# Two value projections turned from token jobs into seven block products, with one order of units and a new deal of VectorE's steps

## The chip, the cores and the metric

One core of one Trainium2 chip runs the whole program. The metric is the device time of the program in microseconds (us). Everything is float32.

## The reference, cut to what matters

Two model blocks run one after the other on 256 tokens of width 1024. The first (16 meta tokens ahead, a mixer, a mixture of 64 experts) isn't touched. The second has two layers. A layer normalises its input and projects it into many parts, runs five branches of width 512 (stick-breaking attention `sb`, matrix memory `ml`, spatial gating `gm`, retention `rt`, attention to a memory `xa`), gates each, and merges them. The change concerns how `ml_v` and `rt_v` are projected:

```python
h = rms_norm_2(x, norm_pre)
proj = h @ w_in                      # 256 x 1024 times 1024 x (many parts of 512)
(sb_q, sb_k, sb_v, sb_z, ml_q, ml_k, ml_v, ml_o, ml_z, ml_i, ml_f,
 gm_u, gm_v, gm_z, rt_q, rt_k, rt_v, rt_z, xa_q, xa_z, gates) = jnp.split(proj, split_points, axis=-1)
...
h_ml = mlstm(heads(q_ml), heads(k_ml), heads(ml_v), ml_i + b_igate, ml_f + b_fgate)
y_ml = flat(head_norm(h_ml)) * jax.nn.sigmoid(ml_o)
...
y_rt = flat(head_norm(retention(rotary(heads(rt_q), positions), rotary(heads(rt_k), positions), heads(rt_v))))
...
ys = [y_sb * silu(sb_z), y_ml * silu(ml_z), y_gm * silu(gm_z), y_rt * silu(rt_z), y_xa * silu(xa_z)]
```

## The kernel before

**Units.** A projection of 512 columns is a unit: 2 MB of weights in one slot of a ring. Three slots (`RING2`) serve the 18 units of a layer in turn, so a unit's load waits for the last product of the unit three before it. The load of `gm_u` waits also for `in_turned`, the semaphore of the turned copy told of below. The loads are issued by SyncE in the order of `UNITS`.

**Seven products.** Most units are computed by a Strassen-Winograd scheme: operand and weights are cut into two by two blocks, and seven block products take the place of eight. A product is written (unit, n) here, n being 1 to 7 with the numbers of the code. It needs sums of weight blocks, which VectorE computes: two ahead of the unit (`first_sums`: one block in place, and `total`), and two more in place once products 1 and 2 have read the old blocks (`late_block`). Products 1, 6, 5 and 3 are copied out of PSUM by ScalarE as they grow in one bank, and 2, 5 and 4 are added to the copies by VectorE (`add_quarter`) out of another. The weights are the stationary operand (128x128 blocks) and 128 tokens move, so the result is transposed, features on partitions. `STEPS` lists the products of all units; units overlap, so that a unit's products 3 and 4 fall among the first ones of the next. TensorE, ScalarE and VectorE each take the list in pieces with `run(n)`, and what stands between those pieces is the rest of the layer, written out by hand. So each engine's order is fixed in the code.

**Token jobs.** The value units `ml_v` and `rt_v` (and `sb_v`, `gm_v`) need tokens on partitions. They are computed straight: two jobs (`t0`, `t1`, `on_tokens`), in each of which 128 tokens are stationary and all 512 columns move over 8 matmuls. ScalarE copies the result out; VectorE has no part but to subtract each head's mean (`centre_values`). Around such a unit the chain is cut: the unit before it ends first, and the next begins fresh (`FRESH`).

**The stretch of the change.** In a layer come, after stick-breaking attention: memory attention in 4 heads (its last head with the convolutions of `ml_q` and `ml_k` on VectorE), then the silu of both, then the 4 heads of matrix memory (`ml_weights`, then four steps that divide by the denominator), then retention. Retention needs `rt_q` and `rt_k` rotated by position: ScalarE issues, when `rt_k` is whole, a copy of both with the halves of the partitions turned (`in_turned`, line 1211), and VectorE then rotates them in 4 pieces of 3 instructions (lines 1610 to 1612). Behind that VectorE has the head scale of memory, the operand sums of the normalised input for the last two units (`x_sum`, read by `gm_u` and `gm_z`), the centring of `rt_v`, and the first retention weights (`rt_weights(0)`, line 1620), on which TensorE's first retention product (line 763) waits. After 4 retention heads comes the merge (line 906).

## Time and profile before

| | |
|---|---|
| time, median of 3 runs | 2171.55 us (2168.73 to 2171.88) |
| profiled execution, its own time | 2167.41 us |
| span of the profiled execution | 2165.6 us |
| TensorE (PE) busy | 1859.7 us, 86% |
| VectorE (DVE) busy | 1036.2 us, 48% |
| ScalarE (ACT) busy | 408.3 us, 19% |
| mean granted TensorE clock | 0.944 |

The first block takes the first 290 us or so, the experts up to about 1188 us; layer 1 of the second block follows, and layer 2 from about 1673 us to the end. Each float32 matmul of the program stands as two records in the trace. Records overlap at their ends, so the distance between start times tells more than their durations. SPq, ACTq are the engines' DMA issues.

### The profile page before, as it was taken

To read this page: it belongs to the slowest core of one execution; us is meant where nothing else is said; L and a number is where in the kernel's file an instruction comes from. 1 tells how busy PE (TensorE), PEld (TensorE's weight loads), DVE (VectorE), ACT (ScalarE), POOL (GpSimd) and SP (SyncE) were. 2 spreads that over 40 slices of the span, in tenths; PEclk is the share of its full clock that TensorE was granted. 3 is DMA by queue.
4 is the path that set the end of the run, shared out by engine and by line. 5 is a ranking of instruction groups with operands and counts; after the bars stand their busy time and mean duration, and the time that the engine had idled before them with its cause. 6 is when DMAs were issued, how large, how long until landed. Compare 5 with 4: busy or idle time off the path is not lost. (4 is left out here: it accounts for less than half of the span.)

```text
span 2165.6 us, 27491 instructions
## 1 busy us (share of the span) xinstructions
PE 1859.7 (86%) x11570; PEld 1163.1 (54%) x11570; DVE 1036.2 (48%) x1612; ACT 408.3 (19%) x787; POOL 0.2 (0%) x4
## 2 busy tenths in 40 slices
PE   8999976666767778766676999999999999999998
PEld 5687833333223333322232798974447798974445
DVE  7858522111112222221212668778663558778662
ACT  1123300000000000000000233323323233323322
POOL 0000000000000000000000000000000000000000
PEclk9999999988988888998879999999999999999999
DMA  7222899999999999999999443365433443464430
GB/s 315 78 78 103 327 432 430 434 428 432 430 431 431 432 429 432 429 433 429 433 430 410 170 147 127 144 235 204 162 148 117 141 156 122 148 242 189 175 136 20
DMA packets 32375, 595.02 MB, mean 275 GB/s; under 512 B 3966, under 2 KB 5248, under 8 KB 7560
## 3 DMA queue, kind: packets, MB, share of 16 engines
q1 hardware_dynamic: 30344, 584.31, 65.5%
q10 hardware_dynamic: 1920, 9.09, 1.3%
q8 instruction: 87, 1.43, 0.3%
q14 instruction: 24, 0.20, 0.0%
HBM read 590.22 MB, written 1.06 MB: 273 GB/s over the span
## 5 line engine op out<-in xcount | busy, mean ns | idle before, releaser
L2305 PE MATMUL ps<-ring,arena 128*32 128x512 f32 x2032 | 287.1, 717 | 169.6 <-DMA ring<-in_w_experts 160.9
L906 PE MATMUL ps<-ring,arena 128*128 128x512 f32 x656 | 286.4, 592 | 0.0
L2305 PEld LDWEIGHTS ps<-ring,arena 128*32 128x32 f32 x2032 | 72.9, 128 | 367.2 <-issue 233.0
L906 PEld LDWEIGHTS ps<-ring,arena 128*128 128x128 f32 x656 | 124.3, 190 | 155.0 <-issue 155.0
L2339 PE MATMUL ps<-ring,arena 128*32 128x256 f32 x2016 | 149.2, 446 | 51.6 <-DMA ring<-in_w_experts 50.2
L720 PE MATMUL ps<-arena,ring 128*128 128x128 f32 x1536 | 183.0, 275 | 0.9 <-ACT ring L1049 0.9
L720 PEld LDWEIGHTS ps<-arena,ring 128*128 128x128 f32 x1536 | 177.3, 192 | 3.2 <-issue 1.9
L2970 DVE COPY arena<-ps 128x256 f32<-128x256 f32 x64 | 27.2, 425 | 258.1 <-PE ps L2339 258.1
L720 PE MATMUL ps<-early,ring 128*128 128x128 f32 x1152 | 137.1, 275 | 0.0
L720 PEld LDWEIGHTS ps<-early,ring 128*128 128x128 f32 x1152 | 133.3, 192 | 1.2 <-issue 1.0
L2339 PEld LDWEIGHTS ps<-ring,arena 128*32 128x32 f32 x2016 | 70.0, 125 | 117.0 <-issue 71.9
L2960 DVE TENSOR_TENSOR arena<-arena,ps 128x512 f32<-128x512 f32 x16 | 11.0, 689 | 232.6 <-PE ps L2305 232.6
L1984 PE MATMUL ps<-arena,ring 128*128 128x272 f32 x448 | 107.0, 393 | 0.0
L2259 PE MATMUL ps<-arena 128*128 128x256 f32 x256 | 76.7, 423 | 34.9 <-DVE arena L2970 34.9
L1984 PEld LDWEIGHTS ps<-arena,ring 128*128 128x128 f32 x448 | 83.6, 189 | 22.9 <-issue 5.7
L2955 DVE TENSOR_SCALAR arena<-arena 128x512 f32<-128x512 f32 x16 | 6.9, 429 | 170.9 <-ACT arena L2522 170.9
L2259 PEld LDWEIGHTS ps<-arena 128*128 128x128 f32 x256 | 45.6, 199 | 74.8 <-DVE arena L2970 70.8
L2520 ACT COPY arena<-ps 128x256 f32<-128x256 f32 x16 | 6.0, 373 | 364.8 <-PE ps L2297 364.8
L2291 PE MATMUL ps<-arena 128*128 128x128 f32 x512 | 61.1, 277 | 12.8 <-DVE arena L2965 12.7
L2291 PEld LDWEIGHTS ps<-arena 128*128 128x128 f32 x512 | 58.4, 192 | 18.9 <-issue 14.2
L906 PE MATMUL ps<-early,arena 128*128 128x512 f32 x144 | 64.7, 592 | 0.0
L2531 ACT COPY arena<-ps 128x512 f32<-128x512 f32 x16 | 9.4, 587 | 276.7 <-PE ps L2327 276.7
(478 smaller groups left out, 2473.3 us busy)
## 6 DMA issues: line engine op xcount, KB each, us to landing
ring<-in_w_experts SPq DMA_DIRECT2D x88, 4096.0 KB, 23.4
ring<-in_w_layers SPq DMA_DIRECT2D x64, 2048.0 KB, 7.7
ring<-in_w_experts SPq DMA_DIRECT2D x13, 2048.0 KB, 11.8
ring<-in_w_first SPq DMA_DIRECT2D x9, 2048.0 KB, 8.2
early<-in_w_layers SPq DMA_DIRECT2D x6, 2048.0 KB, 8.3
arena<-in_w_mem SPq DMA_DIRECT2D x4, 2048.0 KB, 20.7
ring<-in_w_first SPq DMA_DIRECT2D x4, 512.0 KB, 5.7
early<-in_w_experts SPq DMA_DIRECT2D x1, 2048.0 KB, 25.6
```

Of the source, the lines that this page charges most:

```text
L720: last = pe.matmul(ps[:, bank, s * P:(s + 1) * P], lhs[:, s, k, :], rhs[:, k, :], start=(p in (1, 2, 7) and s == 0 and k == 0), stop=(s == ...
L906: last = pe.matmul(ps[:, bank, :], lhs[:, k, :], rhs[:, k, :], start=(first and k == 0), stop=(k == n - 1), skip_group_check=True)
L1984: last = pe.matmul(out, w[:, k, :], (gained if n < RAW else a)[:, k, :], start=(k == 0), stop=(k == KD - 1))
L2259: last = pe.matmul(ps[:, 4 + q, (k % 2) * SEQ:(k % 2 + 1) * SEQ], y_slot[:, k * P:(k + 1) * P], back, start=True, stop=True)
L2291: last = pe.matmul(ps[:, 4 + k // 4, (k % 4) * P:(k % 4 + 1) * P], xn[:, tt, k * P:(k + 1) * P], onehot[:, tt, :], start=(tt == 0), stop=( ...
L2305: last = pe.matmul(ps[CAP * e:CAP * (e + 1), v // 4, :], xg[:, (v % 4) * 2 + k, CAP * e:CAP * (e + 1)], w[:, k, e, :], start=(v % 4 == 0 a ...
L2339: last = pe.matmul(ps[CAP * e:CAP * (e + 1), 2 + q % 2, 0:SEQ], mid_t[:, c, CAP * e:CAP * (e + 1)], w[:, c, e, :], start=(c == 0), stop=(c ...
L2520: act.copy(back, ps[:, 7, 0:SEQ]).then_inc(sem("back"), 1)
L2531: act.copy(xr(mid_t), ps[:, 6, :]).then_inc(sem("mid_t"), 1)
L2955: mc.link(dve.tensor_scalar(gate_e, gate_e, 1.0, None, ALU.add))
L2960: dve.tensor_tensor(mid, gate_e, ps[:, 1, :], ALU.mult).then_inc(sem("mid"), 1)
L2970: dve.tensor_copy(y_slot[:, q * SEQ:(q + 1) * SEQ], ps[:, 2 + q % 2, 0:SEQ]).then_inc(sem("y_slot"), 1)
```

## The change

`ml_v` and `rt_v` leave the token jobs and enter the chain of seven products as all others. For them the operands change places: the token block is stationary, and 256 columns of weights move, so the result still has tokens on partitions. `rt_v` moves ahead of `rt_z`, so that all units follow one order, without cuts. Each of the chains' pieces on the three engines is dealt anew, and on VectorE several steps move: the centring of `ml_v` behind the silu products, the gate product of `ml_z` into the last head of memory, chain steps between the four pieces of the rotation, the centring of `rt_v` ahead of the chain steps there; on ScalarE the exponential of the gate `rt_z` goes from the first retention head to the second.

```diff
-CHAIN = ("sb_z", "sb_q", "sb_k", "xa_q", "xa_z", "ml_q", "ml_k", "ml_o", "ml_v", "ml_z", "rt_q", "rt_k", "rt_z", "rt_v", "gm_u", "gm_z")
+CHAIN = ("sb_z", "sb_q", "sb_k", "xa_q", "xa_z", "ml_q", "ml_k", "ml_o", "ml_v", "ml_z", "rt_q", "rt_k", "rt_v", "rt_z", "gm_u", "gm_z")
-ON_TOKENS = ("sb_v", "ml_v", "rt_v", "gm_v")
+ON_TOKENS = ("sb_v", "gm_v")
+VALUES = ("ml_v", "rt_v")
...
-        def quarter(v, p):
+        def quarter(name, p):
+            v = target[name]
+            if name in VALUES:
+                m, at = {1: (0, 0), 2: (0, 0), 3: (0, SEQ), 6: (1, 0), 4: (1, 0), 5: (1, SEQ)}[p]
+                return v[:, m, at:at + SEQ]
```

On TensorE:

```diff
-                    for s in range(2):
+                    if name in VALUES:
+                        for k in range(4):
+                            last = pe.matmul(ps[:, bank, 0:SEQ], rhs[:, k, :], lhs[:, :, k, :], start=(p in (1, 2, 7) and k == 0), stop=(k == 3), skip_group_check=True)
+                    for s in range(0 if name in VALUES else 2):
...
-                    run(2 if hd + 1 < NH else 1)
+                    run(2 if hd + 1 < NH else 4)
...
-                run(9)
+                run(11)
...
-                w("ml_vc", 2, 2)
                 w("xa_y", NH, NH)
                 for hd in range(NH):
                     run(2)
+                    if hd == 0:
+                        w("ml_vc", 2, 2)
...
                 head_var("mlh", 4)
-                run(4)
+                run(9)
```

On VectorE, in the last head of memory attention and behind it:

```diff
-                        convolve("ml_k", 1)
-                    run(2 if hd + 1 < NH else 1)
+                    run(2)
                     if hd == 3:
-                        convolve("ml_k", 2)
-                        convolve("ml_k", 3)
+                        for i in range(1, 4):
+                            convolve("ml_k", i)
...
-                run(2)
+                run(5)
                 w("ml_qke", 1, 1)
                 dve.tensor_scalar(wide_flat, wide_flat, 1e18, None, ALU.min).then_inc(sem("ml_qkm"), 1)
-                centre_values("ml_v", ml_v, ml_sum, "ml_vc")
                 run(3)
...
                 run(2)
-
+                centre_values("ml_v", ml_v, ml_sum, "ml_vc")
+                run(2)
                 gate_bound("ml_o")
```

On VectorE, in the heads of memory, the rotation and behind it:

```diff
+                    if hd == 3:
+                        gate_times("ml_z")
                     w("mo_ps", NH, hd + 1)
...
                 run(3)
-                gate_times("ml_z")
                 w("in_turned", 32, 32)
                 for i in range(4):
+                    if i:
+                        run((2, 1, 2)[i - 1])
...
                 operand_sums(an, x_sum, "x_s", (4, 0))
+                centre_values("rt_v", rt_v, rt_sum, "rt_vc")
                 run(4)
-                centre_values("rt_v", rt_v, rt_sum, "rt_vc")
```

In the new file the lines stand some lines earlier: VectorE's additions are line 1335 (1342 before), its weight sums lines 1308 and 1312 (`first_sums`), 1320 and 1322 (`late_block`) (1317, 1321, 1329, 1331 before), the convolutions 1481 and 1483 (1491, 1493), the memory attention product 1537 (1548).

VectorE, last head of memory attention from the second convolution of `ml_k` to the clamp ahead of the silu, before:

```order
L1491 TENSOR_SCALAR arena<-ring,arena 128x256
L1493 SCALAR_TENSOR_TENSOR arena<-ring,arena 128x256 x3
L1491 TENSOR_SCALAR arena<-ring,arena 128x256
L1493 SCALAR_TENSOR_TENSOR arena<-ring,arena 128x256 x3
L1491 TENSOR_SCALAR arena<-ring,arena 128x256
L1493 SCALAR_TENSOR_TENSOR arena<-ring,arena 128x256 x3
L1548 TENSOR_TENSOR arena<-arena,ps 128x256
L1342 TENSOR_TENSOR ring<-ps,ring 128x2x128
L1317 TENSOR_TENSOR ring<-ring 128x2x512
L1321 TENSOR_TENSOR arena<-ring 128x1024
L1559 TENSOR_SCALAR ring<-ring 128x2048
```

The same place after, with the addition of (ml_v, 2) and a sum ahead of it:

```order
L1335 TENSOR_TENSOR ring<-ps,ring 128x256
L1320 TENSOR_TENSOR ring<-ring,arena 128x2x512
L1481 TENSOR_SCALAR arena<-ring,arena 128x256
L1483 SCALAR_TENSOR_TENSOR arena<-ring,arena 128x256 x3
...
L1537 TENSOR_TENSOR arena<-arena,ps 128x256
L1322 TENSOR_TENSOR ring<-ring,arena 128x2x512
L1308 TENSOR_TENSOR ring<-ring 128x2x512
L1312 TENSOR_TENSOR arena<-ring 128x1024
L1335 TENSOR_TENSOR ring<-ps,ring 128x2x128
L1335 TENSOR_TENSOR ring<-ps,ring 128x256
L1548 TENSOR_SCALAR ring<-ring 128x2048
```

One addition and one sum now stand ahead of the three convolutions, and behind the attention product a sum and the two first sums of `ml_z` stand ahead of the addition of (ml_o, 4); before, that addition came right behind the attention product.

VectorE, from the last head of memory to the rotation, before (1593 to 1596 are the head's four steps, 1381 and 1382 the gate product of `ml_z`, 1610 to 1612 the rotation's first piece; the two additions on one row are (rt_k, 4) and (rt_z, 5)):

```order
L1593 SCALAR_TENSOR_TENSOR ring<-ps,ring 128x256
L1594 TENSOR_TENSOR ring<-ring,ps 128x256
L1595 RECIPROCAL ring<-ring 128x256
L1596 TENSOR_TENSOR arena<-ps,ring 128x256
L1331 TENSOR_TENSOR ring<-ring,arena 128x2x512
L1342 TENSOR_TENSOR arena<-ps,arena 128x2x128 x2
L1381 TENSOR_TENSOR arena<-arena,early 128x1024
L1382 TENSOR_TENSOR arena<-arena,ring 128x1024
L1610 TENSOR_TENSOR ring<-ring,arena 128x512
```

After (1371 and 1372 are the gate product, 1584 to 1587 the head's steps; the addition of 128x2x128 is (rt_k, 4)):

```order
L1371 TENSOR_TENSOR arena<-arena,early 128x1024
L1372 TENSOR_TENSOR arena<-arena,ring 128x1024
L1584 SCALAR_TENSOR_TENSOR ring<-ps,ring 128x256
L1585 TENSOR_TENSOR ring<-ring,ps 128x256
L1586 RECIPROCAL ring<-ring 128x256
L1587 TENSOR_TENSOR arena<-ps,ring 128x256
L1322 TENSOR_TENSOR ring<-ring,arena 128x2x512
L1308 TENSOR_TENSOR ring<-ring 128x2x512
L1312 TENSOR_TENSOR arena<-ring 128x1024
L1335 TENSOR_TENSOR arena<-ps,arena 128x2x128
L1335 TENSOR_TENSOR arena<-ps,arena 128x256
L1602 TENSOR_TENSOR ring<-ring,arena 128x512
```

The gate product went from behind the addition of (rt_k, 4) to ahead of the head's steps, and the first sums of `rt_z` came in ahead of that addition. Between the rotation's first piece and the first retention weights, the pieces of the chain now are, on the same engine:

```order
L1604 TENSOR_TENSOR arena<-arena,ring 128x512
L1335 TENSOR_TENSOR arena<-ps,arena 128x2x128
L1320 TENSOR_TENSOR ring<-ring,arena 128x2x512
...
L1322 TENSOR_TENSOR ring<-ring,arena 128x2x512
...
L1308 TENSOR_TENSOR ring<-ring 128x2x512
L1312 TENSOR_TENSOR arena<-ring 128x1024
L1335 TENSOR_TENSOR arena<-ps,arena 128x256
...
L1335 TENSOR_TENSOR arena<-ps,arena 128x2x128 x2
L1320 TENSOR_TENSOR ring<-ring,arena 128x2x512
L1612 TENSOR_TENSOR ring<-ps,arena 128x384
```

Before, one addition and the two first sums of `gm_u` stood there.

## Rows read from the trace of the kernel before

**Rows 1.** The page: engines' busy time, share of the span, instructions

```profile
PE 1859.7 (86%) x11570; PEld 1163.1 (54%) x11570; DVE 1036.2 (48%) x1612; ACT 408.3 (19%) x787; POOL 0.2 (0%) x4
```

**Rows 2.** Busy times by stretch, layer 1

```profile
core 0: us, PE busy (x) PEld busy (x) DVE busy (x) ACT busy (x) POOL busy (x), PEclk, DMA share, GB/s
1325.73:1430.38 104.65, 104.65 (x724) 85.90 (x723) 86.11 (x136) 30.62 (x55) 0.00 (x0) 1.00 0.49 177
```

**Rows 3.** TensorE's timeline, layer 1: start, us, what, count

```profile
1319.89 1.95 PE L720 MATMUL ps<-early,ring 128*128 128x128 f32 x16
1321.68 1.03 PE L839 MATMUL ps<-arena 128*128 128x256 f32 x4
1322.54 1.03 PE L805 MATMUL ps<-arena,ring 128*128 128x256 f32 x4
...
1346.39 7.03 PE L670 MATMUL ps<-ring,arena 128*128 128x512 f32 x16
1353.26 3.73 PE L720 MATMUL ps<-arena,ring 128*128 128x128 f32 x32
```

**Rows 4.** VectorE's timeline, layer 1, memory attention to silu; idle time in brackets

```profile
1327.18 0.43 DVE L1342 TENSOR_TENSOR ring<-ps,ring 128x256 f32<-128x256 f32 x1 [0.56 <-PE ps L720]
1329.16 0.17 DVE L1483 RECIPROCAL arena<-arena 128x2 f32<-128x2 f32 x1 [1.55 <-ACT arena L1141]
...
1346.96 0.42 DVE L1548 TENSOR_TENSOR arena<-arena,ps 128x256 f32<-128x256 f32 x1
1347.30 0.42 DVE L1342 TENSOR_TENSOR ring<-ps,ring 128x256 f32<-128x256 f32 x1
1347.63 1.22 DVE L1317 TENSOR_TENSOR ring<-ring 128x1024 f32<-128x1024 f32 x1
1348.88 1.23 DVE L1321 TENSOR_TENSOR arena<-ring 128x1024 f32<-128x1024 f32 x1
1350.03 1.22 DVE L1559 TENSOR_SCALAR ring<-ring 128x2048 f32<-128x2048 f32 x1
...
1354.08 0.69 DVE L1554 TENSOR_REDUCE ring<-ring 128x4 f32<-128x512 f32 x1 [1.51 <-ACT ring L1033]
...
1357.03 0.43 DVE L1342 TENSOR_TENSOR arena<-ps,arena 128x256 f32<-128x256 f32 x1 [1.54 <-PE ps L720]
```

**Rows 5.** VectorE's timeline, layer 1, heads of memory to first retention weights

```profile
1374.58 0.42 DVE L1593 SCALAR_TENSOR_TENSOR ring<-ps,ring 128x256 f32<-128x256 f32 x1
...
1399.00 0.42 DVE L1593 SCALAR_TENSOR_TENSOR ring<-ps,ring 128x256 f32<-128x256 f32 x1
...
1402.04 1.22 DVE L1331 TENSOR_TENSOR ring<-ring,arena 128x1024 f32<-128x1024 f32 x1
1404.25 0.42 DVE L1342 TENSOR_TENSOR arena<-ps,arena 128x256 f32<-128x256 f32 x1 [1.00 <-issue]
...
1408.59 1.22 DVE L1381 TENSOR_TENSOR arena<-arena,early 128x1024 f32<-128x1024 f32 x1
...
1411.73 0.69 DVE L1610 TENSOR_TENSOR ring<-ring,arena 128x512 f32<-128x512 f32 x1 [0.67 <-DMA ring<-arena]
...
1430.38 0.55 DVE L1620 TENSOR_TENSOR ring<-ps,arena 128x384 f32<-128x384 f32 x1
```

**Rows 6.** ScalarE's timeline, layer 1: the issue of the turned copy

```profile
1404.76 1.18 ACTq L1211 DMA_DIRECT2D ring<-arena  x2
```

**Rows 7.** TensorE's timeline, layer 1: first retention product, start of the merge

```profile
1431.47 0.60 PE L763 MATMUL ps<-ring,arena 128*128 128x256 f32 x2
...
1457.57 3.60 PE L906 MATMUL ps<-ring,arena 128*128 128x512 f32 x8
```

**Rows 8.** VectorE's timeline, layer 2: first retention weights

```profile
1915.72 0.55 DVE L1620 TENSOR_TENSOR ring<-ps,arena 128x384 f32<-128x384 f32 x1
```

**Rows 9.** Two bursts among the experts: TensorE's timeline, and the second's clock

```profile
427.52 3.64 PE L2305 MATMUL ps<-ring,arena 128*32 128x512 f32 x32 [3.26 <-DMA ring<-in_w_experts]
...
1034.77 6.21 PE L2305 MATMUL ps<-ring,arena 128*32 128x512 f32 x32 [4.29 <-DMA ring<-in_w_experts]
...
1034.80:1041.00 6.20, 6.18 (x32) 1.33 (x32) 0.88 (x2) 0.00 (x0) 0.00 (x0) 0.58 0.98 423
```

More of the change, by code:

```diff
@@ L88, in chain_steps @@
     for name in CHAIN:
-        if name in ON_TOKENS:
-            steps += [(name, "t0"), (last, 3), (last, 4), (name, "t1")]
-            last = None
-            continue
         steps += [(name, 1), (name, 2)] + ([(last, 3)] if last else []) + [(name, 6)] + ([(last, 4)] if last else []) + [(name, 7), (name, 5)]
@@ L98 @@
 STEPS = chain_steps()
-HALVED = [n for n in CHAIN if n not in ON_TOKENS]
-FRESH = [n for i, n in enumerate(CHAIN) if i == 0 or CHAIN[i - 1] in ON_TOKENS]
-PRODUCTS = [s for s in STEPS if s[0] in HALVED]
-COPIES = [s for s in PRODUCTS if s[1] in (1, 6, 5, 3)]
-ADDS = [s for s in PRODUCTS if s[1] in (2, 5, 4)]
-TOKEN_JOBS = [(n, i) for n in ("gm_v", "sb_v", "ml_v", "rt_v") for i in range(2)]
+HALVED = CHAIN
+COPIES = [s for s in STEPS if s[1] in (1, 6, 5, 3)]
+ADDS = [s for s in STEPS if s[1] in (2, 5, 4)]
+TOKEN_JOBS = [(n, i) for n in ("gm_v", "sb_v") for i in range(2)]
 GATES = ("sb_z", "xa_z", "ml_o", "ml_z", "rt_z", "gm_z")
@@ L509, in build_program @@
                   "ml_q": wide[:, 0:4, 3:3 + SEQ], "ml_k": wide[:, 4:8, 3:3 + SEQ], "ml_o": ml_o, "ml_z": y_all[:, 1],
-                  "rt_q": rt_q, "rt_k": rt_k, "rt_z": y_all[:, 3], "gm_u": gm_u, "gm_z": gm_zt}
+                  "rt_q": rt_q, "rt_k": rt_k, "rt_z": y_all[:, 3], "gm_u": gm_u, "gm_z": gm_zt,
+                  "ml_v": ml_v, "rt_v": rt_v}
         gate_at = {"sb_z": gate_tmp, "xa_z": gate_tmp, "ml_o": ml_o, "ml_z": gate_tmp, "rt_z": ml_o, "gm_z": gm_rows[:, 1:3, :]}
@@ L665, in on_tokens @@
                     t = unit_slot(u).rearrange("p (s k m) -> p s k m", s=4, k=KD)
-                    if name != "sb_v":
-                        before = HALVED[HALVED.index(CHAIN[CHAIN.index(name) + 1]) - 2]
-                        after_copy(pe, l, before, 3) if m == 0 else after_add(pe, l, before, 4)
                     for k in range(KD):
@@ L1055, in run @@
                     for name, p in itertools.islice(chain, n):
-                        if name in ON_TOKENS:
-                            m = ("t0", "t1").index(p)
-                            take(name, m, (ml_v if name == "ml_v" else rt_v)[:, m, :])
-                        else:
-                            halved(name, p)
+                        halved(name, p)
                 def gate_exp(name):
@@ L1349, in halved @@
                         add_quarter(name, p)
-                    onward = i + 1 < len(HALVED) and HALVED[i + 1] not in FRESH
+                    onward = i + 1 < len(HALVED)
                     if p == 2:
                         late_block(name, 1)
-                        if name in FRESH:
+                        if i == 0:
                             late_block(name, 2)
@@ L1549, in centre_values @@
                 def centre_values(name, v, sums, done):
+                    whole(dve, l, name)
                     for m in range(2):
-                        evacuated(dve, job(name, m))
                         heads = v[:, m, :].rearrange("p (h n) -> p h n", h=NH)
```

39 lines of the change are left out of this document (16 added, 23 removed).

## The prediction

> **What bounds the kernel now.** I read the page first, for the busy shares and the slices, then the busy times by stretch, then TensorE's and VectorE's timelines through layer 1 (of the second block), and last the same places of layer 2. TensorE is busy 86% of the span [rows 1], but the missing 14% lie elsewhere, in the experts' weight streaming. In the stretch that the change touches, from the last maximum of memory attention to the first retention weights, TensorE is busy 104.65 of 104.65 us at full clock, while VectorE has 86.11 us of work and so 18.5 us of idle time [rows 2]. The reader should see two things: every microsecond of TensorE work taken out here can come off the time, and VectorE, second to it, has little to give.
>
> **What TensorE saves.** A value projection now is two jobs of 16 matmul records of 512 columns. One job takes 6.87 us (1346.39 to 1353.26) [rows 3], a unit 13.74. Seven block products of 4 matmuls replace it, each 8 records of 256 columns. Four such records took 0.86 us (1321.68 to 1322.54) [rows 3], so a product takes 1.72 to 1.75 as the start times round; I take 1.74, and a unit 12.16. For bounds: the existing product of 16 records of 128 columns takes 1.79 (1319.89 to 1321.68) [rows 3], which would make it 12.5. The saving is 1.58 us a unit (1.2 at the other bound), 3.2 a layer, 6.3 in all. With TensorE the only bound the time would fall by that.
>
> **What VectorE gets.** Each value unit now needs the four weight sums and three additions out of PSUM. A sum is 1.15 to 1.25 us from start to start (1347.63, 1348.88, 1350.03), an addition 0.34 (1346.96, 1347.30, 1347.63) [rows 4]. That is 4.8 + 1.0 = 5.8 us a unit, 11.5 a layer, against 18.5 of idle time [rows 2]. ScalarE's two copies of 512 columns become four of 256; it is busy 30.62 of the 104.65 us [rows 2], so its idle time hides them, and if not, each would hold up one product by less than a microsecond. Since VectorE works its list in order, what counts is where those 11.5 us fall. I follow its list through layer 1 with the durations of before; I write (unit, n) for the n-th product.
>
> *Up to memory's first head.* The first two sums for ml_v (2.4 us) go ahead of the reciprocal at 1329.16, which had waited 1.55 us, with 0.56 more before the addition at 1327.18 [rows 4]: 0.2 to 0.3 is left over. Then come, up to the first head's first step at 1374.58 [rows 5], one addition and one sum ahead of the last three convolutions, one sum and two additions behind: 2 x 1.15 + 3 x 0.34 = 3.3. Of the waits there before, 1.51 at 1354.08 and 1.54 at 1357.03 [rows 4], some 1.3 stay: VectorE must still see (ml_z, 2) end and ScalarE finish the sigmoid. So the first head is late by 0.2 + 3.3 - 3.05 + 1.3, less 0.2 for the small wait for the head's own weights that the lag swallows: 1.5 us.
>
> On TensorE this stretch has a new stall. (ml_z, 2) waits for the addition of (ml_o, 4), which stands behind the three convolutions, a sum and the two first sums of ml_z. The last attention product of VectorE moves from 1346.96 [rows 4] by 0.2 + 0.34 + 1.15 to 1348.65; adding 0.34, 1.15, 2.4 and the addition's 0.42 it ends at 1353.0. TensorE began (ml_z, 1) at 1353.26 [rows 3]; without two jobs of 6.87, with five products of ml_v at 1.74 and with (ml_z, 1) itself at 1.79 it is there at 1350.0. It stands 3 us: nearly the savings of both units are gone at this one wait.
>
> *Through the heads.* In head 3 the two multiplications of ml_z's gate (1.22 at 1408.59 and its like) [rows 5] now stand ahead of the head's own steps. They were free before: they ran while the turned copy of rt_q and rt_k was in flight. So the last head's first step moves from 1399.00 [rows 5] by 1.5 + 2.45 - 0.15 to 1402.8. Behind it stand, before the addition that completes rt_k, the sum as before and now the two first sums of rt_z (2.4), while a wait of 1.00 disappears. The addition goes from 1404.25 [rows 5] to 1409.45, 5.2 late.
>
> *The turned copy.* ScalarE issues it when rt_k is whole, at 1404.76 [rows 6], and the rotation began at 1411.73, the last 0.67 us of that as a wait for it [rows 5]. Both shift by 5.2: the rotation begins at 1416.9. VectorE has done all else by 1410.1 and stands 6.8 us. That is the step that wastes most; the cover that it had is gone.
>
> *Rotation to retention.* From 1411.73 to the first retention weights at 1430.38 there were 18.65 us of unbroken work [rows 5]. Added are four additions in place of one (1.0) and three sums (3.45) for rt_z, rt_v and gm_u, 4.5 in all. The weights start at 1430.38 + 5.2 + 4.5 = 1440.1 and end at 1440.6, and TensorE's product on them, at 1431.47 before [rows 7], starts at 1440.7: 9.2 us later. Behind it stand the same twelve products and three heads as before, 26.1 us up to the merge at 1457.57 [rows 7], so the delay passes whole into the merge, where TensorE is again the bound.
>
> **The sum.** 9.2 us a layer. TensorE would reach that product at 1431.47 - 3.2 = 1428.3 unhindered, so it stands 12.4 us a layer: 3 at (ml_z, 2), some 4 at (gm_u, 1) and (gm_u, 2), whose weights load only after the turned copy and whose bank waits for an addition between rotations, 0.7 for the operand sums of x, the rest, 4.3 to 4.7, for the first retention weights. In layer 2 the same first weights began at 1915.72 [rows 8], 485.3 after layer 1's, by the same chain: 18.4 for both.
>
> **The clock.** In the layers it is 1.00. Among the experts the same 32 records took 3.64 us after TensorE had stood 3.26, but 6.21 after 4.29 [rows 9] (the levels are 1.2 and 2.4 GHz). The level is no longer full there: 0.58 on the mean of that burst [rows 9]. So the stall of 4.3 may cost 0 to 2.6 us more, the stall of 3 hardly any. Before the layers' stalls TensorE is dense, unlike in those rows; I take 1 a layer.
>
> The Trainium skill's "TensorE: Matmul & The Clock Gate" (Why this matters for your kernels) warns of exactly such gaps between bursts, after which the clock falls back. By it alone the full price would be due in each layer, 5.2 instead of 2.
>
> Together +20.4. On the profiled execution's own 2167.4 that is 2187.8; the runs' median, 2171.55, lies 4.1 above it and gives 2192. I say 2190. What a measurement of this kernel can tell from no change is about 0.2%, 4.3 us.
>
> **The rivals.**
> - *VectorE's idle time takes the work* (the other side). 11.5 us fit into 18.5, and TensorE's 6.3 come off: 2165. It decides if the first retention weights end by 1428.3 in layer 1. For it: the sums alone; the rotation is now interleaved with chain steps, which helps TensorE's products in between. Against: the 6.8 us behind the turned copy can't be filled, for nothing stands ahead of the rotation. 0.07, and 0.04 that it ends within 4 us of now.
> - *The transfer's wait is shorter or half filled.* If VectorE's lag at rt_k were absorbed (the gate's multiplications and the sums of rt_z meeting waits that I don't see), only the 4.5 behind the rotation less the old slack of 0.5 and the lag of 1.5 would stay: 3 to 5.5 a layer, 2178 to 2183. 0.14.
> - *The clock falls at both stalls of each layer.* 2 x 2.6 a layer on top of 9.2, less what VectorE's chain hides: 2198 to 2200. 0.08.
> - *The new products are no cheaper* (token blocks as weights, strided rows moving): then TensorE saves nothing, but it only stands shorter, since VectorE's list sets the time. Also 2190; inside my main case.
>
> My forecast, 14 to 24 us slower, has 0.67; its own range is 2184 to 2196. The range for 8 in 10 takes in most of the milder case and nearly all of the clock's: 2176 to 2199. Faster by over 0.2%: 0.07. Within: 0.05, a hundredth of it the mildest of the milder case. Slower: 0.88.
>
> **What the profile after would show.** Records of 256 columns for the values at 217 ns; TensorE idle ahead of (ml_z, 2) for about 3 us, released by VectorE's addition; VectorE idle about 6.8 us ahead of the first rotation, released by the transfer; the two gate multiplications ahead of the last head; TensorE idle 4 us ahead of the first retention product, released by the weights; the merge starting 9 us later in layer 1 and 18 in layer 2, and the time from first merge product to layer end unchanged. The forecast is wrong if VectorE passes these places with waits that swallow the added work, so that rt_k is whole by 1405.

## The result

The changed kernel takes 2191.14 us in the median (2190.13 to 2191.19), the kernel before, run beside it, 2171.72 (2168.73 to 2172.44). The ratio is 1.0091, with a 95% interval of 1.0071 to 1.011: slower by 0.9%, and forecast was 2190. A fourth execution of the changed kernel took 2758.38 us at a mean granted clock of 0.647 instead of 0.941 to 0.943, a slow state that no comparison here rests on; the median counts it, and without it is 2191.09. Run again on another chip it took 2190.24 against 2169.85, ratio 1.0097 (1.0082 to 1.0113).

The page of the changed kernel, answering [rows 1], and its chain of what ended last, by engine:

```profile
PE 1862.0 (85%) x11666; PEld 1187.9 (54%) x11666; DVE 1057.9 (48%) x1640; ACT 408.6 (19%) x795; POOL 0.2 (0%) x4
...
PE 38%; DVE 6%; issue 1%; DMA 1%; ACT 0%; ACTq 0%; DVEq 0%
```

TensorE has 6.3 us less to do at full clock and is yet busy 2.3 us longer, so it ran more of its work at a lower clock; some 5 of these 8.6 us are found in the two layers below, and where the rest lies isn't shown. The chain, which held 0% of VectorE before, now runs through VectorE for 6% of the span.

TensorE's timeline of the changed kernel, answering [rows 3] and [rows 7]: first product of each layer, a value product and its successor, in layer 1 each wait over 0.5 us, in layer 2 the two longest, and the first merge product.

```profile
1189.39 10.97 PE L731 MATMUL ps<-ring 128*128 128x512 f32 x25
...
1340.16 1.89 PE L712 MATMUL ps<-arena,early 128*128 128x256 f32 x8
1341.89 0.60 PE L821 MATMUL ps<-arena 128*128 128x128 f32 x4
...
1353.86 2.72 PE L715 MATMUL ps<-arena,ring 128*128 128x128 f32 x16 [2.75 <-DVE ring L1335]
1356.37 2.93 PE L712 MATMUL ps<-ring,early 128*128 128x256 f32 x8
1359.14 1.95 PE L715 MATMUL ps<-early,arena 128*128 128x128 f32 x16
...
1426.76 2.05 PE L715 MATMUL ps<-arena,ring 128*128 128x128 f32 x16 [1.15 <-DMA ring<-in_w_layers]
1430.88 2.05 PE L715 MATMUL ps<-arena,ring 128*128 128x128 f32 x16 [2.07 <-DVE arena L1335]
...
1436.87 2.02 PE L715 MATMUL ps<-arena 128*128 128x128 f32 x16 [0.64 <-DVE arena L1298]
1442.89 0.70 PE L755 MATMUL ps<-ring,arena 128*128 128x256 f32 x2 [4.00 <-DVE ring L1612]
...
1453.09 0.60 PE L755 MATMUL ps<-ring,arena 128*128 128x256 f32 x2
...
1470.73 3.60 PE L899 MATMUL ps<-ring,arena 128*128 128x512 f32 x8
...
1687.45 13.97 PE L731 MATMUL ps<-ring 128*128 128x512 f32 x32 [0.20 <-ACT ring L1075]
...
1851.49 2.05 PE L715 MATMUL ps<-arena,ring 128*128 128x128 f32 x16 [2.75 <-DVE ring L1335]
1853.38 1.89 PE L712 MATMUL ps<-ring,early 128*128 128x256 f32 x8
...
1938.94 1.22 PE L755 MATMUL ps<-ring,arena 128*128 128x256 f32 x2 [4.00 <-DVE ring L1612]
...
1966.69 3.60 PE L899 MATMUL ps<-ring,arena 128*128 128x512 f32 x8
```

Where the trace of before has TensorE busy without a break [rows 2], it now stands five times, four of them for VectorE and once for the load of gm_u's weights. The two kernels' layers can be compared free of what happens among the experts by the time from a layer's first product to its first merge product: 281.34 us in layer 1 (1189.39 to 1470.73) and 279.24 in layer 2 (from 1687.45). In the kernel before these are 269.18 and 268.76, from these rows and the merge at 1457.57 of [rows 7]:

```profile
1188.39 13.97 PE L739 MATMUL ps<-ring 128*128 128x512 f32 x32
...
1674.30 13.97 PE L739 MATMUL ps<-ring 128*128 128x512 f32 x32 [0.21 <-ACT ring L1084]
...
1943.06 3.60 PE L906 MATMUL ps<-ring,arena 128*128 128x512 f32 x8
```

So the two layers take 560.58 instead of 537.94 us, 22.6 more. The second run of the changed kernel gives 560.31.

VectorE's timeline, answering [rows 4] and [rows 5]: the first and last head of memory, the additions (rt_k, 4) and (rt_v, 5), the rotation's start, the operand sum that (gm_u, 6) waits for, and the first retention weights.

```profile
1378.61 0.42 DVE L1584 SCALAR_TENSOR_TENSOR ring<-ps,ring 128x256 f32<-128x256 f32 x1
...
1405.32 0.42 DVE L1584 SCALAR_TENSOR_TENSOR ring<-ps,ring 128x256 f32<-128x256 f32 x1
...
1411.87 0.42 DVE L1335 TENSOR_TENSOR arena<-ps,arena 128x256 f32<-128x256 f32 x1
1414.07 0.42 DVE L1335 TENSOR_TENSOR arena<-ps,arena 128x256 f32<-128x256 f32 x1 [1.78 <-ACT arena L1044]
1419.25 0.69 DVE L1602 TENSOR_TENSOR ring<-ring,arena 128x512 f32<-128x512 f32 x1 [4.75 <-DMA ring<-arena]
...
1436.04 0.69 DVE L1298 TENSOR_TENSOR arena<-arena 128x512 f32<-128x512 f32 x1
...
1442.29 0.55 DVE L1612 TENSOR_TENSOR ring<-ps,arena 128x384 f32<-128x384 f32 x1
```

ScalarE's issue of the turned copy, answering [rows 6]:

```profile
1412.38 1.18 ACTq L1202 DMA_DIRECT2D ring<-arena  x2
```

Layer 1 begins 1.00 us later in this trace than in that of before, for reasons that lie ahead of it; net of that the last head is 5.3 late, the addition that completes rt_k 6.6, the rotation 6.5, the retention weights 10.9.

The clock granted to TensorE, by stretch: behind the first stall of layer 1, behind the first retention product, and behind the first stall of layer 2.

```profile
core 0: us, PE busy (x), PEclk, DMA share, GB/s
1353.86:1356.37 2.51, 2.51 (x17) 0.74 0.04 16
1356.40:1360.00 3.60, 3.60 (x17) 0.71 0.00 0
1442.90:1444.80 1.90, 1.90 (x9) 0.74 0.00 0
1444.80:1448.00 3.20, 3.20 (x20) 0.62 0.00 0
...
1851.49:1853.38 1.89, 1.89 (x17) 1.00 0.08 35
```

(ml_z, 2) and (ml_v, 3) took 2.51 and 2.77 us in layer 1 where full clock takes 1.79 and 1.73: 1.75 lost. From the first retention product to the second it was 10.20 us, against 8.46 at full clock: 1.74 lost. In layer 2 the same stall of 2.75 cost nothing. The books of layer 1 close: the waits, from start to start, are 2.91 + 1.35 + 2.33 + 0.80 + 4.23 and 0.23 of small gaps, 11.85; with 3.49 of clock and less 3.16 saved by the two units that gives 12.18, and the layer became 12.16 longer.

### The profile page after: what moved, and what is told of

Its sections match the earlier page's. It is cut to its first block and busy times, and to the rows that moved or that the text cites. A ratio compares the mean times of both kernels' runs of the same rounds, so it can differ in the third digit from the quotient of the medians.

```text
span 2189.3 us, 27769 instructions
## 1 busy us (share of the span) xinstructions
PE 1862.0 (85%) x11666; PEld 1187.9 (54%) x11666; DVE 1057.9 (48%) x1640; ACT 408.6 (19%) x795; POOL 0.2 (0%) x4
## 5 line engine op out<-in xcount | busy, mean ns | idle before, releaser
L2297 PE MATMUL ps<-ring,arena 128*32 128x512 f32 x2032 | 281.5, 705 | 161.6 <-DMA ring<-in_w_experts 151.6
L715 PE MATMUL ps<-arena,ring 128*128 128x128 f32 x1536 | 185.8, 277 | 12.8 <-DVE ring L1335 5.5
L2283 PE MATMUL ps<-arena 128*128 128x128 f32 x512 | 61.1, 277 | 12.8 <-DVE arena L2957 12.7
## 6 DMA issues: line engine op xcount, KB each, us to landing
arena<-in_w_mem SPq DMA_DIRECT2D x4, 2048.0 KB, 20.4
```

What stands on the lines that cost most here:

```text
L715: last = pe.matmul(ps[:, bank, s * P:(s + 1) * P], lhs[:, s, k, :], rhs[:, k, :], start=(p in (1, 2, 7) and s == 0 and k == 0), stop=(s == ...
L2283: last = pe.matmul(ps[:, 4 + k // 4, (k % 4) * P:(k % 4 + 1) * P], xn[:, tt, k * P:(k + 1) * P], onehot[:, tt, :], start=(tt == 0), stop=( ...
L2297: last = pe.matmul(ps[CAP * e:CAP * (e + 1), v // 4, :], xg[:, (v % 4) * 2 + k, CAP * e:CAP * (e + 1)], w[:, k, e, :], start=(v % 4 == 0 a ...
```

## The experiments

All times are medians. "Over before" is the difference to the kernel before that ran beside it on the same chip; its median was 2171.92 for the first four runs, 2169.05 for the next four, 2169.85 for the rest. "Layers" is the time from first product to first merge product, summed over both layers, from the run's trace, as above. The first retention product is counted from the layer's first product; with the retention heads moved (last four rows) it stands for something else.

| run | time | over before | ratio, 95% interval | layers | first retention product, layers 1, 2 |
|---|---|---|---|---|---|
| before | | | | 537.94 | 243.08, 242.66 |
| changed kernel | 2191.14 | 19.4 | 1.0071 to 1.011 | 560.58 | 253.50, 251.49 |
| the same again (e11) | 2190.24 | 20.4 | 1.0082 to 1.0113 | 560.31 | 253.50, 251.36 |
| e1 | 2189.99 | 18.1 | 1.0063 to 1.0096 | 558.94 | 251.12, 251.39 |
| e2 | 2185.0 | 13.1 | 1.0045 to 1.0083 | 554.56 | 248.46, 250.76 |
| e3 | 2195.18 | 23.3 | 1.0093 to 1.0126 | 564.07 | 253.67, 253.24 |
| e3b | 2189.67 | 20.6 | 1.0077 to 1.0108 | 560.19 | 252.09, 251.62 |
| e4 | 2187.04 | 15.1 | 1.0053 to 1.0087 | 555.64 | 251.88, 251.36 |
| e8 | 2178.87 | 9.8 | 1.0026 to 1.0057 | 548.08 | 248.08, 247.60 |
| e5 | 2182.3 | 13.3 | 1.0041 to 1.0072 | 552.05 | 248.89, 247.48 |
| e9 | 2179.5 | 9.7 | 1.0026 to 1.0057 | 547.51 | 255.87, 257.11 |
| e7 | 2167.28 | -1.8 | 0.998 to 0.9998 | 536.98 | 251.18, 251.27 |
| e10 | 2168.16 | -1.7 | 0.9982 to 1.0 | 537.22 | 251.13, 251.56 |
| e12 | 2163.59 | -6.3 | 0.9964 to 0.9984 | 533.36 | 249.41, 249.43 |

**e11, the changed kernel again.**

> The changed kernel itself, on the same chip as these runs, as the base for them: 18 to 20 us above the kernel before. The clock behind the two long stalls of a layer is expected to scatter from run to run: each of the four places costs 0 or 1.7 us, or more, so the runs lie up to 3 us apart.

It came out 20.4 us above the kernel before, just over the 18 to 20 expected, and its executions lie 2.8 us apart. Its trace puts the loss of clock behind the stall of 2.75 us into layer 1 and not layer 2 again.

**e1, the gate product back in its old place.**

```diff
-                if hd == 3:
-                    gate_times("ml_z")
...
             run(3)
+            gate_times("ml_z")
             w("in_turned", 32, 32)
```

> The changed kernel with the gate product of ml_z (2.45 us on VectorE) put back behind the next three steps of the product order, where it stood in the kernel before, and nothing else. Theory (VectorE's own list of work ahead of the rotation binds: what is put ahead of the addition that completes rt_k delays the rotation, the retention weights and TensorE by its whole length): the retention weights come 2.4 us earlier in each layer, TensorE's wait for the first of them falls from 4.0 us to about 1.6, and the time falls by 4.5 to 5 us against the changed kernel, to about 2186.5; a little more where the clock no longer falls behind the shorter wait (up to 1.7 us a layer, then 2183). Rival (TensorE's own earlier stalls set the end, VectorE has slack there): less than 1 us, 2190 to 2191.

Measured: 1.2 us by the medians, 1.3 by the differences to before, 1.6 in the layers. Neither value held as it stood, and the rival's was the nearer. The trace tells why. In layer 1 the first retention product comes 2.38 us earlier, as theory says. In layer 2 it comes 0.10 earlier: there this run lost clock behind the stall of 2.75 us, where the changed kernel had lost none. The wait for the retention weights stayed at 4.00 us in both layers, and not 1.6: the shorter waits are those at gm_u.

**e2, the first sums of rt_z behind the addition of (rt_k, 4) as well.**

```diff
-                    if p == 6 and onward:
+                    if p == 6 and onward and name != "rt_v":
                         first_sums(HALVED[i + 1])
+                    if (name, p) == ("rt_k", 4):
+                        first_sums("rt_z")
```

> The run above and also the first two weight sums of rt_z (2.4 us on VectorE) put behind the addition that completes rt_k. Theory (VectorE's list ahead of the rotation binds): another 2.4 us a layer off the rotation; the wait of TensorE for the first retention weights is gone, so part of the second gain meets the end of that wait: 7 to 10 us below the changed kernel, about 2182. Rival 1 (what is moved behind the addition returns between rotation and weights, since VectorE is idle there only 6.5 us and the transfer is on its way): 5 us in all, as for the run above alone. Rival 2 (TensorE's stalls are independent of VectorE's list): under 2 us in all.

Measured: 6.3 us less over before than the changed kernel, 6.0 in the layers: between the two. Again TensorE waits 4.00 us for the first retention weights in each layer. That number doesn't move, because both ends hang on VectorE's list: (gm_u, 6) waits for the operand sum at line 1298, and the weights stand a fixed piece of list behind it, 6.25 us in the changed kernel (1436.04 to 1442.29) and 6.26 here.

**e4, the clock held.** Dummy products keep TensorE busy in the stalls; the next product overwrites what they write.

```diff
+                        if name == "ml_z":
+                            w("mg_x", 1, 1)
+                            hold_clock(pe, 2, 12)
...
+                    if hd == 0:
+                        hold_clock(pe, 4, 16)
                     w("rt_s", NH, hd + 1)
```

> The changed kernel with dummy matrix products on TensorE in the two long stalls of each layer (12 ahead of the second product of ml_z, 16 ahead of the first retention head), which write banks that the next product overwrites: the stalls stay, the engine is busy in them. Theory (the low clock behind the stalls costs 1.7 us each, in three of the four places): the granted clock stays high behind them and the time falls by 3 to 5 us, to 2186 to 2188. Rival (the low clock behind the stalls is hidden, as TensorE meets VectorE again at the next wait): under 1 us. Rival 2 (the dummy products run over the end of the stall): 1 to 2 us slower.

Measured: 4.3 less over before, 4.94 in the layers, as theory had it. TensorE's timeline of this run, layer 1 (L648 are the dummies, L718 and L758 the products of lines 715 and 755):

```profile
1351.13 2.84 PE L648 MATMUL ps<-arena 128*128 128x128 f32 x24
1354.05 2.05 PE L718 MATMUL ps<-arena,ring 128*128 128x128 f32 x16
1355.94 1.89 PE L715 MATMUL ps<-ring,early 128*128 128x256 f32 x8
...
1437.28 3.74 PE L648 MATMUL ps<-arena 128*128 128x128 f32 x32
1441.45 0.70 PE L758 MATMUL ps<-ring,arena 128*128 128x256 f32 x2 [0.43 <-DVE ring L1617]
...
1450.01 0.60 PE L758 MATMUL ps<-ring,arena 128*128 128x256 f32 x2
```

The product behind the first stall takes 1.89 us and not 2.51, and the distance of the retention products is 8.56 and not 10.20. VectorE's rotation came 1.64 us earlier too (228.22 behind the layer's first product, 229.86 before): what the clock costs at the first stall passes into VectorE's list. This is also the cleanest reading of the stalls by themselves: the first retention product is 8.80 and 8.70 us later than before.

**e8, e4 with both moves of e2.**

> The run with the dummy products in both stalls and, on top, the gate product of ml_z and the first sums of rt_z behind the addition that completes rt_k. Without the scatter of the clock the worth of the two moves should show alone: in the runs so far the first retention product came 3.3 and 2.4 us earlier than in the changed kernel, net of the clock. Theory (part of the 4.9 us of moved work comes back, since TensorE's own product of rt_k now ends last, and VectorE has only some of its idle time left): 5 to 6 us below the run with the dummy products alone, about 2181.5. Rival (both moves count whole): 9.7 us below, about 2177.5.

Measured: 5.3 us less over before than e4, which is theory's 5 to 6; in the layers of the two traces 7.56 less, between the two values. Without the clock's scatter the two moves bring the first retention product forward by 3.80 and 3.76 us. They moved 4.85 of work: a microsecond comes back, since VectorE has then caught up with TensorE's (rt_k, 4) and waits 0.94 us for it (1.00 in the kernel before).

**e3, the chain's steps earlier among the convolutions.** The addition on which the stall at (ml_z, 2) hangs is taken two convolutions earlier.

```diff
-                        for i in range(1, 4):
+                        convolve("ml_k", 1)
+                        run(3)
+                        for i in range(2, 4):
                             convolve("ml_k", i)
...
-                run(5)
+                run(2)
                 w("ml_qke", 1, 1)
```

> The changed kernel with three steps of the product order (addition of quarter 2 of ml_v, the late sums and the first sums of ml_z, the addition that completes ml_o) taken two convolutions earlier on VectorE, so that the stall of 2.9 us at the second product of ml_z goes; VectorE's amount of work is the same. Theory (VectorE's list ahead of the rotation and of the retention weights sets the end): the stall of 2.9 us goes and the loss of clock behind it (1.7 us in layer 1) too, but VectorE reaches the rotation at nearly the same time, so that most of it appears again as a longer wait at the first retention head: only 1 to 3 us below the changed kernel, about 2189. Rival (stalls of TensorE add up, each is worth its own length): 5.5 us of idle time and 1.7 us of clock, 2184.

Both were wrong: 4 us slower than the changed kernel. ScalarE's timeline of this run, layer 1, and with it TensorE's:

```profile
1354.15 1.91 ACT L1163 ACTIVATE ring<-arena 128x2048 f32<-128x2048 f32 x1 [10.09 <-DVE arena L1483]
...
1355.97 0.15 ACT L1165 COPY ring<-ps 128x8 f32<-128x8 f32 x1
1356.02 0.38 ACT L1044 COPY ring<-ps 128x256 f32<-128x256 f32 x1
```

```profile
1349.81 3.73 PE L715 MATMUL ps<-arena,ring 128*128 128x128 f32 x32
1356.44 3.62 PE L712 MATMUL ps<-ring,early 128*128 128x256 f32 x8 [2.90 <-ACT ring L1044]
```

The stall at (ml_z, 2) is gone: x32 in one row are (ml_z, 1) and (ml_z, 2) without a break. But VectorE's convolutions end later, ScalarE stands 10.09 us on them with its exponential, and the copy of (ml_v, 5), long ready, is queued behind it. TensorE stands 2.90 us one product later, and its clock falls.

**e3b, ScalarE's copies ahead of that exponential,** on top of the edit of e3.

```diff
+                w("mc_ps", 1, 1)
+                act.copy(ml_col, ps[:, 3, 0:8]).then_inc(sem("ml_col"), 1)
+                run(2)
                 w("ml_conv", 1, 1)
                 act.activation(wide_flat, ml_qk, ACT.Exp, scale=-1.0).then_inc(sem("ml_qke"), 1)
-                w("mc_ps", 1, 1)
-                act.copy(ml_col, ps[:, 3, 0:8]).then_inc(sem("ml_col"), 1)
-                run(2)
```

> The run that took three steps of the product order two convolutions earlier on VectorE was 4 us slower than the changed kernel: its convolutions ended 4.5 us later, ScalarE's exponential of them waited, and behind that the copy for which TensorE then waited 2.9 us. Here ScalarE makes that pair of copies ahead of the exponential too. Theory: the stall of 2.9 us goes from both places, with the clock's loss behind it, but VectorE's list is as long as before and the value heads start no earlier: 0 to 3 us below the changed kernel, 2188 to 2191, and the waits ahead of the retention heads grow by what went. Rival (the stalls add up): 5.5 of idle and 1.8 to 3.5 of clock, 2182 to 2184.

Measured: 0.4 less in the layers than the changed kernel and 1.2 more over before, so no change that can be told; the time of 2189.67 is in theory's range. Instead of one stall of 2.75 there are two of 1.09 and 0.99 us, and the first retention product stands at 252.09 and 251.62. In e4, which keeps the stall and only holds the clock, it stands at 251.88 and 251.36. So of the standing at this place 0.7 us a layer went, and the retention began no earlier for it (0.2 us later than in e4): beyond the clock, this part was worth nothing, which fits a start of the retention that VectorE's list sets. For the whole stall of 2.75 us the run doesn't show it, since 2.08 us remained. (The text on record speaks of a pair of copies; only that of (ml_v, 5) came ahead, that of (ml_z, 1) stayed behind the exponential, hence the 1.09.)

**e5, without the value units' weight sums.** The eight sums a layer are replaced by empty instructions.

```diff
+                    if name in VALUES:
+                        dve.nop().then_inc(sem("w_sum"), 1)
+                        if name != HALVED[0]:
+                            after_product(dve, l, HALVED[HALVED.index(name) - 1], 6)
+                        dve.nop().then_inc(sem("w_sum"), 1)
+                        return
                     dve.tensor_tensor(b12, b22, b12, ALU.subtract).then_inc(sem("w_sum"), 1)
...
+                    if name in VALUES:
+                        dve.nop().then_inc(sem("w_sum"), 1)
+                        return
                     if k == 1:
```

> The changed kernel with the four weight sums of each of the two value projections left out on VectorE (empty instructions in their place, so the seven products of ml_v and rt_v take the raw blocks and their output is not the reference's); TensorE's work, the order and all waits stay. VectorE is relieved of 8 sums of 1.15 to 1.25 us, 9.6 us a layer, and keeps the three additions of each unit. Theory (the added weight sums are what turns TensorE's saving into stalls): the stalls at the second product of ml_z, at gm_u and at the first retention head go nearly all, TensorE's saving of 3.2 us a layer shows, and the time is 2165 to 2169, below the kernel before. Rival (the order in which the steps were dealt out, not the amount, makes the stalls): at most half of them goes, 2178 to 2185. The dividing point is the kernel before, 2172.

Theory fell here. Taking all 9.6 us a layer off VectorE gives back 8.5 in both layers, and the kernel stays 13.3 over before. VectorE's wait in this run, ahead of the rotation in layer 1:

```profile
1412.05 0.42 DVE L1344 TENSOR_TENSOR arena<-ps,arena 128x256 f32<-128x256 f32 x1 [1.96 <-ACT arena L1044]
1417.05 0.69 DVE L1611 TENSOR_TENSOR ring<-ring,arena 128x512 f32<-128x512 f32 x1 [4.58 <-DMA ring<-arena]
```

VectorE comes to this place 4.6 us sooner than in the changed kernel (the rotation starts 225.25 behind the layer's first product, there 229.86), but the two waits, 6.5 us, stay as they were. And from the rotation's start to the first retention product it is 23.64 us here (1417.05 to 1440.69) as in the changed kernel (1419.25 to 1442.89): no weight sum of a value unit stands in that piece. What was added to it, over the 19.74 of before, are three sums and two additions of rt_z and gm_u that the new deal put there, and one addition of rt_v, (rt_v, 4), of 0.34 us. So the rival, the order, makes the larger part.

**e9, e7: the order mended.** e9 alters only the part behind the memory heads: TensorE takes six more products ahead of the retention heads, and the lists of VectorE and ScalarE there are dealt to match. On TensorE:

```diff
                 head_var("mlh", 4)
-                run(9)
+                run(15)
...
                 for hd in range(NH):
-                    run(2 if hd + 1 < NH else 1)
+                    run(1)
                     w("rt_s", NH, hd + 1)
...
-                    run(2 if hd + 1 < NH else 1)
+                    run(1)
```

On VectorE (`rotate(i)` is a piece of the rotation, three of which stay where they were):

```diff
                 operand_sums(an, x_sum, "x_s", (4, 0))
+                run(5)
+                rotate(3)
+                run(2)
                 centre_values("rt_v", rt_v, rt_sum, "rt_vc")
-                run(4)
                 w("gm_mix", 4, 4)
                 rt_weights(0)
+                rt_weights(1)
                 for hd in range(NH):
-                    run(2 if hd + 1 < NH else 1)
-                    if hd + 1 < NH:
+                    run((2, 1, 1, 1)[hd])
+                    if 1 <= hd < NH - 1:
                         rt_weights(hd + 1)
```

e7 adds the moves of e2, e3 and e3b, and on VectorE two chain steps ahead of the silu products.

> Of the orders mended together, only the part behind the memory heads: TensorE takes six more products ahead of the retention heads and one before and one behind each of them, VectorE makes the fourth piece of the rotation behind the operand sums; the gate product, the first sums of rt_z and the order around the convolutions stay as in the changed kernel. Theory (the 4.0 us ahead of the first retention head with the clock's loss of 1.7 to 2.7 behind it was the largest part, and VectorE's list is only feeding it too early a demand): the wait at the first retention head goes, the ones at the second products of ml_z and gm_u stay, 10 to 14 us below the changed kernel. Rival (VectorE is 10 us late in this stretch and TensorE meets it wherever the heads stand: the wait moves to the products of gm_u and gm_z): 2 to 6 us below it.

> All changes of order together, with the same products and sums: the gate product of ml_z and the first sums of rt_z behind the addition that completes rt_k, the three early steps with ScalarE's copies ahead of its exponential, the fourth piece of the rotation behind the operand sums, and TensorE takes six more products (rt_z to gm_z) ahead of the retention heads, with one before and one behind each head in place of two. Theory (the stalls come of where VectorE's added work stands against TensorE's demands): the wait at the second product of ml_z and the 4.0 us ahead of the first retention head go, 2 us or so a layer stay, and TensorE's saving of 6.3 us shows in part: 2168 to 2172, at or a little below the kernel before. Rival (VectorE has too much work in this stretch whatever the order): some 5 us a layer stay, 2178 to 2182.

e9 is 12.8 us shorter in the layers than the changed kernel as run again beside it (10.7 less over before), which is theory's 10 to 14. e7 is 23.6 shorter than the changed kernel of the result (21.2 less over before), a little more than theory had. e7 has the products, sums and additions of the changed kernel, and lies at 0.9989 of the kernel before, interval 0.998 to 0.9998. All waits of TensorE in its layers that are over 0.4 us, by releaser (total, times, longest), those of lines 984 and 731 as before:

```profile
PE ps L715 <- ACT arena L1044: 2.2, 2, 1.1
...
PE ps L984 <- ACT arena L1228: 1.4, 2, 0.7
PE ps L715 <- ACT ring L1044: 0.9, 2, 0.5
PE ps L715 <- DVE arena L1334: 0.5, 1, 0.5
```

And its rotation, which starts 223.49 us behind the layer's first product (1190.55), as in the kernel before (223.34), with the wait for the transfer down to 0.87:

```profile
1414.04 0.69 DVE L1601 TENSOR_TENSOR ring<-ring,arena 128x512 f32<-128x512 f32 x1 [0.87 <-DMA ring<-arena]
```

VectorE still needs 27.1 us from there to the first retention weights (1441.13), more than ever; only TensorE has six products more to do meanwhile.

**e10, the last wait.** ScalarE's `run(2)` ahead of its exponential becomes `run(3)`, and the `run(2)` behind it `run(1)`.

> The kernel with all the orders mended, and ScalarE's copy of the first product of ml_z ahead of its exponential of the convolutions too; so far only one of the two copies meant stood ahead of it, and TensorE waited 1.1 us for the other in each layer. Theory: that wait goes, 2 to 2.5 us below the kernel with the orders mended, 2165 to 2166 where that stands at 2167.3, 0.2 per cent below the kernel before or somewhat more. Rival (VectorE's list is next, and the wait appears again behind it): under 1 us.

The rival was right: the layers take 537.22, e7's 536.98. TensorE's timeline, layer 1; the wait stands two products later:

```profile
1362.47 1.72 PE L715 MATMUL ps<-early,ring 128*128 128x128 f32 x13 [1.30 <-ACT arena L1044]
```

**e12, e7 without the value units' sums** (the edit of e5).

> The kernel with all the orders mended, and the eight weight sums of ml_v and rt_v left out on VectorE as well (its value projections are computed from the raw blocks and are not the reference's). In the changed kernel leaving them out took 8.3 us off the two layers of the trace. Theory (with the order mended VectorE's sums are ready before TensorE asks for them, and the amount of its work costs next to nothing): 0 to 2 us below the kernel with the orders mended, whose two layers take 537.0 us in the trace; here 535 to 537. Rival (order and amount count for themselves): again some 8 us, 529.

In between: 3.6 less in the layers than e7, by difference to before 4.5. With e5 this makes a square:

| layers, us | sums made | sums left out |
|---|---|---|
| order of the change | 560.6 | 552.05 |
| order mended | 536.98 | 533.36 |

The order is worth 23.6 us with the sums and 18.7 without; the amount of VectorE's work 8.5 in the change's order, 3.6 in the mended one. "Order" means the lists of all three engines, and TensorE's own six products ahead of the retention heads are part of it. The kernel before was not run with that order of TensorE's, so what it would gain by it isn't measured; in each of its layers TensorE has one wait over 0.4 us, of 0.46. e12 leaves TensorE nearly unhindered, 4.6 below before where the two units save 6.3 in all.

## Why the prediction was right, and where its steps were off

- *TensorE saves 1.58 us a unit.* Held: a product of 8 records takes 1.73 (1340.16 to 1341.89).
- *A stall of 3 us at (ml_z, 2).* Held, 2.91 from start to start, released by the addition at line 1335.
- *The chain through VectorE: first head 1.5 late, rt_k 5.2, rotation 5.2, first retention product 9.2.* Measured 3.0, 6.6, 6.5 and 10.4 in layer 1. The 1.4 or so too little is one thing: the clock behind the first stall. The prediction said that a stall of 3 us costs "hardly any" and put the clock at the end of the sum; it came at the first stall already and went through VectorE's list. With the clock held (e4) the product is 8.80 and 8.70 late: the chain was right to half a microsecond.
- *VectorE idle 6.8 us ahead of the rotation.* Held: 1.78 + 4.75. That this "wastes most" did not hold: with the clock held, undoing the moves behind it was worth 3.8 us a layer and not 4.85, and TensorE's six products ahead of the retention heads (e9) 6.4 a layer, the clock behind the stall that they removed included.
- *4.5 us added between rotation and weights.* 4.4 measured (23.04 against 18.65). The three sums in it are of rt_z and gm_u; of rt_v only one addition stands in there.
- *The stalls: 3, some 4, 0.7, and 4.3 to 4.7.* In the trace 2.91, 1.35 + 2.33, 0.80, 4.23.
- *The clock, 1 us a layer.* This was the term that was mis-sized: 3.5 in layer 1 and about 1.6 in layer 2. e4 took 4.94 off both layers. The second burst of [rows 9], 2.6 for 4.3 us of standing, was the better guide to the sum, though not to one fall: in these two layers the clock fell three times, at 1.6 to 1.75 each. The Trainium skill's "TensorE: Matmul & The Clock Gate" (Why this matters for your kernels) says that a long enough gap between bursts puts the array back to half clock; behind the stalls of 4.00 us this trace agrees each time, with 0.62 in the stretch shown above, and behind the 2.75 only in part. The 5.2 us that the prediction set down by that rule is near the 5.1 of the two layers, but by another make-up: one fall of 2.6 a layer there, three falls here.
- *The total.* 20.4 forecast; 19.4 and 20.4 by the medians, 22.6 in the layers of the two traces. The profiled execution of before lies 4.3 us under its median, that of the changed kernel at it; so the medians are closer to the forecast than the traces, by luck rather than by the working.
- *The rivals.* That VectorE's idle time would take the work was wrong for the order as made, but e7 shows that most of it can be taken: it lies 1.8 us below the kernel before, where the two units save 6.3. The prediction held that the idle time ahead of the rotation can't be filled; with work moved behind the addition that completes rt_k it shrank from 4.75 to 0.70 us (e8, layer 1). The milder case, a shorter wait for the transfer, didn't come. The clock fell at both stalls in layer 1 and at one in layer 2, and cheaper than the 2.6 us a time of that rival. That the products are no cheaper is refuted (1.73 us).
- *What the prediction did not see* is how much of the loss was order. It said that what counts is where the 11.5 us a layer of added work fall, and summed up place by place. But it didn't ask what would be left without that work, which is 14.1 of the 22.6 us (e5), nor whether TensorE had other work to do ahead of the retention heads. In the square above 23.6 us hang on the order and 8.5 on the amount; the two overlap and don't add up.

Open: why the clock fell behind the stall of 2.75 us in some layers and not in others (below), and where each microsecond goes of TensorE's 3.2 a layer that e7 leaves unused, 2.4 in layer 1 and 2.9 in layer 2. Of these 1.25 and 1.29 are the wait for ScalarE's copy and, in layer 2, 0.66 a wait for an addition of VectorE's; the rest are small gaps of 0.1 to 0.3 us.

## What to carry to other kernels

When work moves from the bounding engine to one that works a fixed list, don't compare the amount with that engine's idle time: follow its list to each place where the first engine waits, and then ask whether the first engine has other work to do ahead of that place. A stall shortened or taken away at one place gives nothing if the wait stands again behind it (e3, e10) or the same list decides a later one (e3b); the waits of one engine for another don't add up as terms, the last one shows the list's whole lateness. And if a copy out of PSUM stands in a list behind a wait for something slower, it becomes the next stall (e3).

## What the runs showed of the hardware

- *A stall of TensorE costs more than itself, but not each time.* Behind the stall of 2.75 us the granted clock fell in 6 of 10 layers in which it stood (changed kernel twice, e1, e2, e9), at the cost of about 1.75 us; the others went on at full clock, with the same instructions ahead. Behind the 2.90 us of e3 it fell in both layers, behind the waits of 0.99 to 2.07 us in the stretch of the change in none. Behind the 4.00 us ahead of the first retention product it fell in 14 of 14 layers, and the distance to the second one was 9.94 to 11.21 us in place of 8.5. The levels are 1.2 and 2.4 GHz; the stretches of 0.62 to 0.74 above mix them.
- *Dummy products in a stall pay.* 12 and 16 small products, in the two places, took 4.94 us off two layers (e4), though what TensorE waited for stayed the same.
- *How much of the scatter of the whole time comes from there isn't shown.* The executions of e1 lay between 2186.2 and 2191.11 us, but those of the kernel before, which has none of these stalls, lay between 2168.5 and 2173.55 beside them. The layers of two traces of the changed kernel agreed within 0.3 us.
